# A hybrid decoder layer on 8 cores: background cache copies in pieces of about 4 KB instead of 64 KB

## The chip, the cores and the metric

The kernel runs on the 8 cores of one Trainium2 chip, each core with its own share of the work and no exchange between them. The metric is the time in microseconds of the slowest core. Cores 0 to 3 are one die, cores 4 to 7 the other.

## What is computed

One inference step of one decoder layer for two groups of tokens: a prompt of 2 x 8192 tokens and 128 samples of 8 new tokens each. Cut to what matters here:

```python
def _sample_layer(x, cache_a, caches_b, w_in, b_in, ...):
    qa, ka, va, za, qb, kb, vb, zb, ga, gb = _in_proj(x, w_in, b_in)
    kv_a = jnp.concatenate([cache_a, jnp.stack([ka, va], axis=2)], axis=1)
    oa, _ = _gathered_attention(qa, kv_a[:, :, 0], kv_a[:, :, 1], ...)
    states = [kv_a[:, -ca:]]
    for (win, dil), cache, q, k, v in zip(B_PAIRS, caches_b, qb, kb, vb):
        kv = jnp.concatenate([cache, jnp.stack([k, v], axis=2)], axis=1)
        ...
        states.append(kv[:, -cb:])
    ob = _combine_dilations(outs, lses)
    y = _out_proj(x, oa, ob, za, zb, ga, gb, w_br_a, w_br_b, w_out, ln_g, ln_b)
    return y, states
```

Mixer A is attention with a window of 128 and sinks; mixer B has three head groups B0, B1, B2 with windows of 128, 512 and 2048 and dilations 1, 4 and 16. The window buffers of the samples are part of the output: the old cache moved up by 8 rows, with 8 new rows at its end. So nearly the whole cache, 89 MB on each core, is copied from one place in HBM to another, and no engine computes on it.

## The kernel before, in words

**Work and order.** Each core has 2048 prompt tokens, a halo for the windows, and 16 samples. Tokens are handled in tiles of 128. A planner (`make_plan`, line 74) writes out by hand one order of steps that all five engines follow: projections of a tile (P), gate projections (Z, Z2), rotary (R), transposes (T), scores (QK), probabilities times values (PV), the samples' attention over the cache (CQ, CP, with loads CL), loads of weights (W) and of tiles of X (X). The groups follow one another: B2, B1, B0, then A, whose stage lies roughly between 650 and 1030 us. Then comes the output stage (`pe_output`, `act_output`, `dve_output`, `pool_output`), 33 items over 16 chunks of 128 output columns: the merge gates by a Strassen-like scheme of seven products (M1 to M7), four branch products (MA1, MA2, MB1, MB2) and, once per chunk, the samples' part (S). The results go to HBM as m_s, and the last stage, from about 1670 us, multiplies them by w_out and normalises.

**Queues.** GpSimd issues on q0 the loads that cast float32 to bfloat16: X tiles (line 1379), weights (`w_part`, line 1376; w_za are the gate weights of mixer A, read by TensorE in line 666), the caches of the samples in the form that TensorE needs (cbk, line 1405; read in line 752), and per chunk of the output stage rawa, rawb and yw (`load_raw` and `load_yw`, lines 1455, 1456 and 1460). rawa and rawb are loaded when the S product of the chunk before is done, and VectorE forms combinations of them for the next chunk (line 1243; the tiles are named ct and cd in the rows); yw is loaded when the last product of a chunk is done, and S of the next chunk (line 831) reads it. SyncE issues on q1: X tiles saved and loaded again (xs), state stores, m_s, and the output. ScalarE issues on q10 only the cache copies.

**The copies.** `bg_big` holds 64 copies of 510 rows of cache B2 (1020 KB each) and 16 of 504 rows of B1 (1008 KB); `bg_small` holds 16 copies of 120 rows of B0 (240 KB) and 16 of A (120 KB). `bg_copy` (line 558) issues one, as a single DMA that the hardware splits over 16 DMA engines: 16 contiguous pieces of 65,280 bytes, 64,512, 15,360 or 7,680. In the stage of mixer A ScalarE issues a large copy at every fourth piece of the projections and a small one two pieces later (lines 916 to 921); in the output stage it issues one or two ahead of each item, from the third chunk on (line 990):

```python
                    if a0 + 10 <= piece < a1 - 24:
                        if piece % 4 == 0 and big:
                            bg_copy(e, big.pop(0))
                        if piece % 4 == 2 and small:
                            bg_copy(e, small.pop(0))
```

The only wait for the copies is the last instruction of ScalarE's program (`bg_done`, line 1019).

Of the kernel before, what the change touches and what calls it, by code (L numbers as in the profile page):

```python
# [317 lines left out]
def build_program():  # L318
    nc = bass.Bass("TRN2", target_bir_lowering=False)

    def din(name, shape, dt=F32):
        return nc.dram_tensor(name, shape, dt, kind="ExternalInput").ap()

    def dout(name, shape, dt=F32):
        return nc.dram_tensor(name, shape, dt, kind="ExternalOutput").ap()
# [18 lines left out]
    cache = {"A": din("cache_a", [NSAMP, 128, 256]), "B0": din("cache_b0", [NSAMP, 128, 512]),  # L344
             "B1": din("cache_b1", [NSAMP, 512, 512]), "B2": din("cache_b2", [NSAMP, 2048, 512])}
# [4 lines left out]
    sst = {"A": dout("sst_a", [NSAMP, 128, 256]), "B0": dout("sst_b0", [NSAMP, 128, 512]),  # L350
           "B1": dout("sst_b1", [NSAMP, 512, 512]), "B2": dout("sst_b2", [NSAMP, 2048, 512])}
# [10 lines left out]
    def sem(name):  # L362
        return top.enter_context(nc.semaphore(name))
# [4 lines left out]
    with top:  # L368
# [122 lines left out]
        bg_done = sem("bg_done")  # L491
# [65 lines left out]

        def bg_copy(e, c):
            nm, s, r0, n = c
            e.dma_start(out=sst[nm][s, r0 - 8:r0 - 8 + n, :], in_=cache[nm][s, r0:r0 + n, :]).then_inc(bg_done, 16)  # L560

        def qbd_of(g, e2=None):

# [344 lines left out]
        def act_attention(e):  # L908
# [3 lines left out]
            for st in steps:  # L912
                t, op = st["t"], st["op"]
                g, n = t["g"], t["n"]
                if op in ("P", "Z", "Z2"):
                    piece = st["i"]
# [5 lines that stand above are left out]
# [66 lines left out]
        def act_output(e, big):  # L988
            for it in items:
                q, c, b = it["q"], it["c"], it["bank"]  # L990
                for _ in range(0 if not 2 <= it["l"] < 16 else 2 if it["p"] == 0 else 1 + (it["l"] % 3 > 0)):
                    if big:
                        bg_copy(e, big.pop(0))
                for nm, dst, old in (("M5", gB[0], "T1"), ("M2", gA[1], "T2"), ("M1", gA[0], "T1")):
                    e.wait_ge(g_full, it["full"][nm])
                    if q:
                        e.wait_ge(m_rdy, it["m_before"][old])
                    else:
                        e.wait_ge(y_done, n_y)
                    e.activation(out=dst[:], in_=b[nm][:], func=AF.Copy).then_inc(copied, 1)  # L1000
                for nm, v, col in (("C12", gB[0], 28), ("C21", gA[1], 12), ("C11", gA[0], 12), ("C22", gB[1], 28)):
                    e.wait_ge(g_sum, it["sum"][nm])
                    e.activation(out=v[:], in_=v[:], func=AF.Sigmoid, bias=bfm[:, col + c:col + c + 1]).then_inc(sig_rdy, 1)  # L1003
                if it["samp"]:
                    e.wait_ge(g_full, it["full"]["S"])
                    if it["s_no"]:
                        e.wait_ge(gated, s_items[it["s_no"] - 1]["gated"]["S"])
                    for j, col in enumerate((12, 28)):
                        cols = slice(128 * j, 128 * j + 128)
                        e.activation(out=sS[:, cols], in_=b["S"][:, cols], func=AF.Sigmoid, bias=bfm[:, col + c:col + c + 1]).then_inc(sig_rdy, 1)  # L1010
# [856 lines left out]
```

## Time and profile before

| | |
|---|---|
| Median of 3 runs | 1929.0 us (1925.98 to 1935.94) |
| The profiled execution, its own time | 1920.25 us |
| Its span on the slowest core (core 3) | 1918.5 us |
| Spans of the other cores | 1881.4 to 1915.5 us |
| TensorE busy on core 3 | 1821.9 us of the span |
| Other engines on core 3 | VectorE 1035.1, ScalarE 611.7, GpSimd 569.6 us |
| Moved by DMA on core 3 | 311.56 MB in 83,722 packets |

The rows below are of core 3, where nothing else is said. A busy row gives the share of time in which an engine works; a row of waits gives how long an engine stood idle until a certain other instruction or DMA was done. q0, q1 and q10 are the DMA queues of GpSimd, SyncE and ScalarE. The times from issue to landing of a DMA contain its wait in the queue.

### The profile page before, as it was taken

To read this page: it belongs to the slowest core of one execution; us is meant where nothing else is said; L and a number is where in the kernel's file an instruction comes from. 1 tells how busy PE (TensorE), PEld (TensorE's weight loads), DVE (VectorE), ACT (ScalarE), POOL (GpSimd) and SP (SyncE) were. 2 spreads that over 40 slices of the span, in tenths; PEclk is the share of its full clock that TensorE was granted. 3 is DMA by queue.
4 is the path that set the end of the run, shared out by engine and by line. 5 is a ranking of instruction groups with operands and counts; after the bars stand their busy time and mean duration, and the time that the engine had idled before them with its cause. 6 is when DMAs were issued, how large, how long until landed. Compare 5 with 4: busy or idle time off the path is not lost.

```text
span 1918.5 us, 34412 instructions; the slowest of 8 cores (1881.4 to 1918.5 us)
## 1 busy us (share of the span) xinstructions
PE 1821.9 (95%) x11498; PEld 942.7 (49%) x11498; DVE 1035.1 (54%) x1683; ACT 611.7 (32%) x928; POOL 569.6 (30%) x1206
## 2 busy tenths in 40 slices
PE   5899989999999979999998899999999999999997
PEld 1344444456665645555554444544454444444443
DVE  1445445554666535556667754444444443349877
ACT  0343332223544435565556322222222222100000
POOL 3565546654444432222222112111221212100000
PEclk9999999999999989999999999999999999999999
DMA  9998768998798898875645555655666566998722
GB/s 158 146 158 145 134 128 151 171 167 185 157 177 159 154 160 187 172 168 159 168 120 169 135 140 157 160 157 140 177 149 160 155 149 141 208 279 266 263 77 88
DMA packets 83722, 311.56 MB, mean 162 GB/s; under 512 B 22496, under 2 KB 36320, under 8 KB 74464
## 3 DMA queue, kind: packets, MB, share of 16 engines
q0 software_dynamic: 34848, 123.92, 39.8%
q10 hardware_dynamic: 3584, 89.27, 17.1%
q1 hardware_dynamic: 45120, 96.18, 15.5%
q8 instruction: 98, 1.61, 0.4%
q14 instruction: 72, 0.59, 0.1%
HBM read 388.80 MB, written 133.69 MB: 272 GB/s over the span
## 4 chain that ended last, share of the span: by engine, by line
PE 74%; DMA 13%; DVE 4%; ACT 3%; issue 3%; another core or an unknown queue 1%; POOL 1%; ACTq 0%; DVEq 0%; SPq 0%; POOLq 0%
PE p_acc L653 25%; PE p_g L793 15%; PE p_o L868 11%; PE p_g L816 7%; PE p_acc L675 6%; DMA rawb<-wch 3%; DMA xT<-xt 2%; DMA yw<-wch 2%; PE p_g L831 2%; DMA cbk<-ck_b 2%; DMA w<-w_za 2%; PE p_st L716 2%; PE p_tr L702 1%; DMA biasQ<-bias_b 1%
## 5 line engine op out<-in xcount | busy, mean ns | idle before, releaser
L653 PE MATMUL p_acc<-w,xT 128*128 128x512 bf16 (+1 forms) x2800 | 632.8, 373 | 32.1 <-DMA w<-w_b2kv 16.2
L653 PEld LDWEIGHTS p_acc<-w,xT 128*128 128x128 bf16 x2800 | 261.1, 99 | 301.4 <-issue 70.5
L868 PE MATMUL p_o<-wo,mT 128*128 128x512 bf16 x1088 | 236.8, 381 | 2.6 <-DVE hs L1334 2.6
L957 ACT ACTIVATE PT<-p_st 128x1024 bf16<-128x1024 f32 x165 | 168.1, 1019 | 173.3 <-PE p_st L716 109.7
L1090 DVE TENSOR_TENSOR PT<-PT,maskt 128x1024 bf16<-128x1024 bf16 x165 | 119.1, 722 | 120.0 <-ACT PT L957 118.4
L675 PE MATMUL p_acc<-xT,w 128*128 128x256 bf16 x1536 | 183.4, 274 | 0.0
L793 PE MATMUL p_g<-xx,ct 128*128 128x512 bf16 x768 | 176.2, 379 | 1.3 <-DVE gb_t L1308 0.8
L1487 POOL TENSOR_TENSOR mo<-ga_t,gb_t 128x512 bf16<-128x512 f32 x64 | 83.0, 1303 | 315.9 <-DVE gb_t L1308 281.2
L868 PEld LDWEIGHTS p_o<-wo,mT 128*128 128x128 bf16 x1088 | 106.9, 98 | 132.4 <-issue 5.2
L675 PEld LDWEIGHTS p_acc<-xT,w 128*128 128x128 bf16 x1536 | 146.0, 98 | 27.2 <-issue 9.6
L793 PEld LDWEIGHTS p_g<-xx,ct 128*128 128x128 bf16 x768 | 74.7, 98 | 93.2 <-issue 4.3
L793 PE MATMUL p_g<-xx,rawa 128*128 128x512 bf16 x512 | 117.7, 383 | 0.0
L793 PE MATMUL p_g<-xa,cd 128*128 128x512 bf16 x512 | 117.6, 382 | 0.0
L1056 DVE TENSOR_TENSOR kvf<-p_acc,biasKV 128x512 f32<-128x512 f32 (+1 forms) x90 | 57.2, 635 | 107.3 <-PE p_acc L653 76.1
L1263 DVE TENSOR_TENSOR gb_t<-p_g,gb_t 128x512 f32<-128x512 f32 x32 | 22.1, 690 | 163.2 <-PE p_g L793 163.2
L939 ACT ACTIVATE qT<-p_tr 128x512 bf16<-128x512 f32 x85 | 51.2, 603 | 144.8 <-PE p_tr L702 144.7
L1379 POOL DMA_DIRECT2D xT<-xt x73 | 40.9, 561 | 155.7 <-PE p_acc L653 140.9
L1056 DVE TENSOR_TENSOR qf<-p_acc,biasQ 128x512 f32<-128x512 f32 x85 | 58.5, 689 | 47.9 <-PE p_acc L653 44.4
L1003 ACT ACTIVATE ga_t<-ga_t,bfm_sb 128x512 f32<-128x512 f32 x64 | 46.2, 722 | 110.4 <-DVE ga_t L1272 76.7
L793 PEld LDWEIGHTS p_g<-xx,rawa 128*128 128x128 bf16 x512 | 50.2, 98 | 61.6 <-issue 2.3
L793 PEld LDWEIGHTS p_g<-xa,cd 128*128 128x128 bf16 x512 | 50.1, 98 | 61.2 <-issue 2.0
L1420 POOL CAST qkb<-kvf 128x256 bf16<-128x256 f32 (+1 forms) x90 | 35.2, 391 | 149.9 <-PE p_tr L702 142.7
(157 smaller groups left out, 2515.0 us busy)
## 6 DMA issues: line engine op xcount, KB each, us to landing
sst_b<-cache_b ACTq DMA_DIRECT2D x64, 1020.0 KB, 8.3
xT<-xt POOLq DMA_DIRECT2D x73, 512.0 KB, 10.8
hs<-xo SPq DMA_DIRECT2D x17, 1024.0 KB, 9.0
cbk<-ck_b POOLq DMA_DIRECT2D x16, 1024.0 KB, 11.1
y<-hs SPq DMA_DIRECT2D x16, 1024.0 KB, 8.7
sst_b<-cache_b ACTq DMA_DIRECT2D x16, 1008.0 KB, 8.7
xs<-xT SPq DMA_DIRECT2D x17, 512.0 KB, 9.0
xT<-xs SPq DMA_DIRECT2D x17, 512.0 KB, 7.9
```

The source lines that it names most:

```text
L653: mm = e.matmul(p_acc[st["bank"]][:, 0:st["w"]], lhsT=xT[n % 4][:, k, :], rhs=wslot[st["slot"]][:, k, 0:st["w"]], start=(k == 0), stop=(k ...
L675: mm = e.matmul(p_acc[st["bank"]][:, j * 256:(j + 1) * 256], lhsT=wslot[st["slot"]][:, k, cw * 128:(cw + 1) * 128], rhs=xall[:, s0:s0 + 2, ...
L793: mm = e.matmul(it["bank"][nm][:], lhsT=w[:, k, :], rhs=xp[p][src][:, :, k, :], start=(k == 0 and nm not in ("M7", "M6")), stop=(k == 7), ...
L816: mm = e.matmul(it["bank"][nm][:], lhsT=yw[:, k + (0 if a else 8), :], rhs=y, start=(k == 0), stop=(k == (7 if a else 3)))
L868: mm = e.matmul(po[b][:], lhsT=mT[n % 2][:, k, tl * 128:(tl + 1) * 128], rhs=wo[cg][:, k, :], start=(k == 0), stop=(k == 15))
L939: e.activation(out=qT[:, st["j0"] // 4, t["fi"] % 2], in_=p_tr[:].rearrange("p (a b) -> p a b", a=4), func=AF.Copy).then_inc(tr_free, 1)
L957: e.activation(out=PT[st["u"] % 2][:], in_=p_st[:], func=AF.Exp, scale=SCALE).then_inc(exped, 1)
L1003: e.activation(out=v[:], in_=v[:], func=AF.Sigmoid, bias=bfm[:, col + c:col + c + 1]).then_inc(sig_rdy, 1)
L1056: e.tensor_tensor(out=dst, in0=p_acc[st["bank"]][:, 0:st["w"]], in1=bias, op=ALU.add).then_inc(acc_free[st["bank"]], 1)
L1090: e.tensor_tensor(out=pt, in0=pt, in1=m, op=ALU.mult).then_inc(masked, 1)
L1379: e.dma_start(out=xT[t["n"] % 4], in_=xt_d[t["ti"]]).then_inc(x_in[t["n"] % 4], 16)
L1487: e.tensor_tensor(out=mo[r % 3][:], in0=gA[i][:], in1=gB[i][:], op=ALU.add).then_inc(m_rdy, 1)
```

## The change

The same copies are issued at the same places in the same order, but each is written with an outer dimension of 16, a middle one, and an innermost contiguous run of 1020, 1008 or 960 float32 values. Piece number 16a + b is the a-th piece of the b-th of the 16 parts. For 510 or 504 rows there are 256 pieces, for the 120 rows of B0 64, and for those of A 32.

```diff
         def bg_copy(e, c):
             nm, s, r0, n = c
-            e.dma_start(out=sst[nm][s, r0 - 8:r0 - 8 + n, :], in_=cache[nm][s, r0:r0 + n, :]).then_inc(bg_done, 16)
+            d = sst[nm].shape[2]
+            parts = 16 * (n * d // 16 // 960 if n == 120 else 16)
+            o, i = (v.rearrange("n d -> (n d)").rearrange("(a b c) -> b a c", b=16, c=n * d // parts)
+                    for v in (sst[nm][s, r0 - 8:r0 - 8 + n, :], cache[nm][s, r0:r0 + n, :]))
+            e.dma_start(out=o, in_=i).then_inc(bg_done, 16)
```

## Rows read from the trace of the kernel before

**Rows 1.** The cores: span and mean granted TensorE clock of each

```profile
core 2: 1881.4 us, clock 0.993
core 3: 1918.5 us, clock 0.984
```

**Rows 2.** The page, busy time of each engine, share of the span, instructions

```profile
PE 1821.9 (95%) x11498; PEld 942.7 (49%) x11498; DVE 1035.1 (54%) x1683; ACT 611.7 (32%) x928; POOL 569.6 (30%) x1206
```

**Rows 3.** Busy by stretch, core 3: length, PE, PEld, DVE, ACT, POOL, clock, DMA share, GB/s

```profile
681.00:1010.00 329.00, 306.09 (x2311) 181.65 (x2309) 182.90 (x402) 171.81 (x290) 92.49 (x196) 0.98 0.72 159
```

**Rows 4.** The same view for core 2

```profile
681.00:1010.00 329.00, 318.50 (x2424) 188.94 (x2424) 195.45 (x424) 184.42 (x310) 98.67 (x203) 1.00 0.70 159
```

**Rows 5.** Waits of TensorE, 681 to 1010 us: us in total, times, longest

```profile
PE p_acc L666 <- DMA w<-w_za: 10.4, 2, 10.1
...
PE p_cu L752 <- DMA cbk<-ck_b: 2.8, 2, 1.5
```

**Rows 6.** Waits of TensorE, 1050 to 1670 us

```profile
PE p_g L831 <- DMA yw<-wch: 6.4, 4, 2.8
```

**Rows 7.** Waits of TensorE on core 0, 681 to 1670 us

```profile
PE p_cu L752 <- DMA cbk<-ck_b: 11.8, 3, 5.0
```

**Rows 8.** The chain that ended last, in order of time: start, length, what

```profile
681.91 30.71 DMA w<-w_za
...
782.06 23.28 DMA cbk<-ck_b
...
1356.64 17.37 DMA rawb<-wch
1382.82 7.92 DMA yw<-wch
```

**Rows 9.** DMA queues, 681.9 to 712.6 us: packets, MB, share of 16 engines

```profile
q0 software_dynamic: 728, 2.13, 60.5%
q10 hardware_dynamic: 160, 2.83, 40.8%
```

**Rows 10.** DMA queues, 692 to 697 us

```profile
q10 hardware_dynamic: 13, 0.78, 74.9%
q0 software_dynamic: 15, 0.06, 11.1%
```

**Rows 11.** DMA queues, 1378 to 1386 us

```profile
q10 hardware_dynamic: 53, 2.09, 77.8%
```

**Rows 12.** DMA queues, 1357 to 1367 us

```profile
q10 hardware_dynamic: 48, 2.09, 82.9%
```

**Rows 13.** DMA queues, 947 to 951 us

```profile
q10 hardware_dynamic: 48, 0.12, 9.5%
```

**Rows 14.** DMA queues, 953 to 960 us

```profile
q10 hardware_dynamic: 48, 0.12, 9.2%
```

**Rows 15.** DMA queues, 1029 to 1044 us

```profile
q1 hardware_dynamic: 3238, 4.57, 94.5%
```

**Rows 16.** DMA queues, 681 to 1010 us

```profile
q10 hardware_dynamic: 1920, 36.99, 44.5%
q0 software_dynamic: 5382, 6.45, 16.3%
q1 hardware_dynamic: 8240, 8.42, 10.5%
```

**Rows 17.** Busy by stretch, core 3, 706 to 716.3 us

```profile
706.00:716.30 10.30, 3.54 (x35) 2.94 (x36) 0.00 (x0) 0.55 (x1) 0.89 (x2) 0.51 0.78 96
```

**Rows 18.** Issues of the copies by ScalarE: ns min/median/max, first and last

```profile
L560 ACTq DMA_DIRECT2D sst_b<-cache_b x96: 517/517/1836, 681.3 to 1602.2; - x96
```

**Rows 19.** SyncE in order of time: start, length, instruction

```profile
1028.51 1.02 SPq L1607 DMA_DIRECT2D xa<-xs  x2
1029.58 1.19 SPq L1607 DMA_DIRECT2D xx<-xs  x2
1030.87 2.95 SPq L1574 DMA_DIRECT2D pst_a<-kvf  x1
```

**Rows 20.** Waits of ScalarE over the span

```profile
ACT gb_t L1000 <- PE p_g L793: 123.5, 21, 6.3
```

**Rows 21.** Issues of the w_za loads on core 2: ns, first and last start

```profile
L1376 POOL DMA_DIRECT2D w<-w_za x8: 537/554/602, 648.6 to 672.9; - x8
```

## The prediction

> **What bounds the kernel now.** I read the cores first. The time is that of the slowest core, core 3, at 1918.5 us; its neighbour core 2 runs the same program in 1881.4 us [rows 1]. On core 3 TensorE is busy 95% of the span [rows 2], so the matmuls set the time and a change of transfers can only give back, or add, stalls of TensorE. Next the busy time by stage: between 681 and 1010 us, the stage of mixer A in which the copies begin, TensorE of core 3 works 306.1 of 329 us, that of core 2 318.5 us [rows 3, 4]. So some 12 us of the 37 us between the two are lost there. The waits of TensorE name what for: 10.4 us for the weights w_za and 2.8 us for cbk in this stage, 6.4 us for yw in the output stage [rows 5, 6], all loads that GpSimd issues on q0; core 0 waits 11.8 us for cbk after 681 us [rows 7].
>
> Is it the copies that make them late? The last w_za load is issued at 681.91 us and takes 30.71 us [rows 8]. In these 30.7 us the copies' queue (q10) took 40.8% of the 16 DMA engines and q0 60.5% [rows 9]: all engines were full. And they did not share evenly: from 692 to 697 us q10 held 74.9% and q0, with w_za still to come, 11.1% and 0.06 MB [rows 10]. A copy of 1020 KB is 16 packets of 65,280 bytes, one on each engine. Two copies took 77.8% of 8 us, 3.1 us each, or 82.9% of 10 us, 4.1 us each, where something else pressed on the memory [rows 11, 12]; 3.1 to 4.1 us is then the time for which an engine serves nothing else. The Trainium skill (DMA: Bandwidth & Descriptors, Queues, rings and completion order) says that an engine goes round its queues and changes only after a whole packet. By that rule a short load behind a copy waits out the whole 65,280 bytes, and the rows from 692 to 697 us agree.
>
> **The change part by part.** It moves the same bytes with as many instructions (112), issued at the same places. Each large copy becomes 256 pieces of 4,080 bytes (4,032 for B1), 16 on each engine; the small ones become 64 or 32 pieces of 3,840 bytes. Nothing is added to any engine's instruction list, and nobody waits for a copy until the end of ScalarE's program. There are three things to price.
>
> (1) The price of a piece. No row shows an HBM to HBM packet of 4 KB. If only bytes count, it is 3.1 us / 16 = 194 ns. The nearest rows for the kind of transfer are the 120 KB copies, 16 packets of 7,680 bytes: 9.5% of 4 us = 0.38 us, and 9.2% of 7 us = 0.64 us [rows 13, 14]. A large copy is 8.5 times as many bytes, so at these prices 3.2 or 5.5 us, 1.04 to 1.76 times the 3.1 us. Nearest in piece size are the loads of X from xs before the output stage, in rows of 2 KB: 4.57 MB in 94.5% of 15 us [rows 15], 3.2 us for the bytes of a copy. The two low values agree, so I take 3.4 us a copy, 1.1 times, or 214 ns a piece; the range keeps 1.0 and 1.76. By the Trainium skill (DMA: Bandwidth & Descriptors, Why small descriptors are slow) a packet costs about 3 cycles beside one for each 32 bytes, some 2% of a piece; an estimate by that alone would be 3.2 us a copy and a sum better by 1 us. At 1.1 times, q10's share between 681 and 1010 us goes from 44.5% to 49%, and the engines from 71% to 76% with q0 and q1 [rows 16]: still room.
>
> (2) Loads that collide with a copy.
> - w_za. q0 used 60.5% of 30.7 us, 18.6 us for 728 packets, 16 at a time: 409 ns each [rows 9]. With one packet of each queue in turn, the copies get at most 214/(214+409) = 34% while q0 has work, and copies come often enough to use that. Then w_za is there after 18.6/0.66 = 28 us in the place of 30.7: **-2 us** (I shorten 2.5, as turns are not exact). The cover here is thin: the engines are full, and order alone makes no time. Bounds: if the copies were put off altogether, the stall of 10.1 us goes, with the half clock behind it (granted clock 0.51, the level of 1.2 GHz, for 10.3 us with 3.54 us of busy time, so 1.8 us [rows 17]): -12 us. If a piece costs 1.76 times (341 ns), the share is 45% and w_za takes 34 us: +3 us.
> - cbk. The load issued at 782.06 us took 23.28 us for 128 KB [rows 8]. It has 8 packets per engine. In turn with pieces of 214 ns its own queue is delayed by 8 x 0.21 = 1.7 us, not by one or two packets of 3 to 4 us and those of other loads behind them. TensorE waits 2.8 us for cbk in this stage on core 3 [rows 5], so **-2 us** here (bounds 0 and -2.8); on core 0 I expect some -7 of 11.8 us.
> - yw and rawb, the output stage. rawb is issued at 1356.64 us while two copies run, and lands after 17.37 us; yw, issued at 1382.82 us behind two more, after 7.92 us [rows 8]. While both were queued q10 held 82.9% of the engines [rows 12]. In turns rawb loses at most a third of its time to copies, so it lands some 4 us earlier, and yw 2 us. VectorE, which waits for rawb, then comes on time, and GpSimd issues yw earlier. Of the 6.4 us of waits for yw [rows 6] I take **-5 us**, and -2 us for the short stalls and a drop of clock that follow from them (bounds 0 and -9 together). What was hidden stays hidden: the copies end later by this, and nobody waits for them.
>
> (3) The issue on ScalarE. A copy is issued in 0.52 us; one took 1.84 [rows 18]. The nearest row for a queue that fills is an SP transfer of 128 KB behind four of 1 MB with 512 pieces each: 2.95 us [rows 19]. Two copies in a row make 512 pieces, a quarter of those, so I take 0. Were it 2.4 us more each time, the output stage has cover: ScalarE idles 123.5 us in 21 waits, 5.9 us each, before the copy of M5 out of PSUM [rows 20]. In the mixer A stage it would delay the exp of one score block, up to 5 us in all. Bound: +5 us.
>
> Sum for core 3: -2 - 2 - 5 - 2 = **-11 us**: 1918.5 becomes 1907.5, and the profiled execution 1909 in the place of 1920.25, as 1.75 us lie around the span. That execution was 9 us below the median of the three runs, 1929.0; against the median the forecast is **1918 us**. No other core should overtake: core 0 gains at cbk what core 3 gains elsewhere.
>
> **The rivals.**
> - *The pair evens out.* Core 2 issues its last w_za load at 672.9 us [rows 21], core 3 at 681.91 [rows 8], just as its copies begin: 9 us behind, and 37 at the end. If the packets of 65,280 bytes are what turns a small lag into a large one, because one core's loads wait while both cores copy, then nearly all the loss after 681 us goes: w_za 10, its clock 2, cbk 2, yw 6, clock and small stalls 3 = -23 us, **1906 us**. For it: 12 of the 37 us stand in one stage [rows 3, 4]. Against: full engines. Chance 0.17.
> - *It is work, not order.* The loads are late because engines and memory have too many bytes to move at once, whichever goes first; or an engine already alternates in shares that don't depend on packet size; or the pieces are joined again and nothing changes. w_za's rows (100% full) speak for it, the 74.9% against 11.1% from 692 to 697 us against it. Then -3 us at most, **1926 us**. Chance 0.28.
> - *Pieces are dear (slower).* Starts at multiples of 4,080 bytes are cut unevenly in memory, and a piece has a cost of its own. Place: 681 to 1010 us. With q0 and q1 at 26.8% [rows 16], the engines are full when 44.5% x f = 73.2%, f = 1.64; at 1.76 the excess is 5% of 329 us = 17 us. Half of it would fall on the copies themselves, half on loads; with +3 for w_za, and +3 instead of -7 in the output stage, +14 us: **1943 us**. For it: 0.64 us for 120 KB. Against: 0.38 us for the same, and rows of 2 KB at full rate. The Trainium skill (DMA: Bandwidth & Descriptors, Rules for kernel authors) asks to join small transfers into large ones; that rule would point this way, though the transfer here stays one of 1 MB. Chance 0.13.
>
> **How the numbers follow.** The forecast has 0.42, its own range 1908 to 1927. I count as no change what lies within 0.5%, 9.6 us, about what a measurement of this kernel can tell. The forecast of -11 lies close to that edge: of its 0.42 I put 0.28 as faster, 0.14 as the same. The evened pair adds 0.17 and a lucky part of the work case 0.02 to faster: 0.47. Same: 0.14 + 0.26 = 0.40. Slower: 0.13. The range runs from 1900, under the evened pair, to 1938; it leaves out most of the dear pieces and little else.
>
> **What would show it.** In the changed profile q10 has some 24,000 packets (22,016 pieces and 1,792 closing ones), and between 681 and 1010 us about 49% of the engines; over 70% there means dear pieces. q0 should never stand at a tenth while q10 works. The last w_za load lands in 27 to 30 us, no cbk load after 750 us takes over 12, a rawb load issued under copies lands in 13 us or so, not 17, and TensorE's waits for yw are under 2 us. The copy's issue stays below 0.65 us. The prediction is wrong if q10's share there grows by half, if ScalarE's issues stretch, or if w_za comes as late as before and the time with it.

## The result and the profile after

The changed kernel is **slower: ratio 1.0128 to the kernel before, 95% interval 1.0087 to 1.0169**; medians of six runs each 1949.36 and 1925.93 us. Ratios and intervals use only runs in which no die ran at a lower clock; one run of the changed kernel (2118.64 us) falls out by this. The forecast was 1918 us, the range 1900 to 1938; it stood on the 1929.0 us of three runs, so as a ratio it was 0.994. The slowest core of the profiled execution is now core 4. The cores view (span, mean granted clock) shows that the loss lies on nearly all cores, while core 3, the slowest before, is now the fastest. Which core is slowest is not fixed: in the five runs that count it is 4, 5, 6, 3 and 7.

```profile
core 0: 1937.8 us, clock 0.984
core 1: 1933.5 us, clock 0.982
core 2: 1934.1 us, clock 0.982
core 3: 1901.5 us, clock 0.988
core 4: 1945.6 us, clock 0.981
```

The same view of DMA queues as [rows 16], 681 to 1010 us (packets, MB, share of 16 engines), core 4:

```profile
q10 hardware_dynamic: 10112, 36.99, 58.2%
q0 software_dynamic: 5356, 6.41, 15.5%
q1 hardware_dynamic: 8219, 8.40, 12.0%
```

The same 36.99 MB of copies took 44.5% of the engines and take 58.2%. I call **price** the engine time for 1.0448 MB, the bytes of one large copy: share x length of the stretch x 1.0448 / MB. Here it is 0.582 x 329 x 1.0448 / 36.99 = 5.41 us, against 4.14. It is the time for which the packets occupy the engines, and with it whatever they wait for there; the experiments show that it changes with the place of the copies too. I worked it out for each core; the means of eight cores are in the table of the experiments: 4.14 to 5.49 us in the stage of mixer A, 3.31 to 4.09 us in the output stage (1110 to 1640 us). In the kernels of that table single cores lie up to 0.3 us from the mean, so small differences between kernels are not safe.

Waits of TensorE (us in total, times, longest) from 681 to 1030 us, then from 1070 to 1690 us, core 4:

```profile
PE p_cu L756 <- DMA cbk<-ck_b: 8.7, 3, 3.6
...
PE p_acc L670 <- DMA w<-w_za: 2.3, 1, 2.3
```

```profile
PE p_g L835 <- DMA yw<-wch: 22.9, 10, 4.0
PE p_g L797 <- DVE ga_t L1286: 3.3, 4, 1.3
PE p_g L835 <- DVE ga_t L1276: 2.6, 1, 2.6
PE p_g L797 <- DVE gb_t L1312: 2.3, 4, 0.6
```

The wait for w_za fell from 10.4 to 2.3 us [rows 5]; that for yw rose from 6.4 to 22.9 [rows 6]. On cores 0, 1, 2, 6 and 7 the wait for yw is 19 to 28 us too, on cores 3 and 5 it is 12 and 16.

Where the time goes can be read from a stretch that begins and ends with the same work, from the yw load issued at 1120 us to the one fourteen chunks later. These are its rows (length, busy time of PE, PEld, DVE, ACT, POOL, then clock, DMA share, GB/s), core 3 of the kernel before and core 4 of the changed one:

```profile
1120.40:1646.20 525.80, 520.50 (x2857) 254.29 (x2856) 230.44 (x364) 139.72 (x225) 99.45 (x114) 1.00 0.63 156
```

```profile
1120.10:1674.50 554.40, 525.86 (x2830) 258.87 (x2857) 230.00 (x364) 139.71 (x225) 99.56 (x114) 0.98 0.67 150
```

Both kernels are level at 1120 us, and the stretch is 28.6 us longer, as much as the whole span (27.1 us). In it the waits for yw grew from 4.0 to 20.9 us, those for VectorE from 0.8 to 5.6, and TensorE's busy time for the same work by 5.4 us, as its clock fell.

The chain that ended last shows one place of a late yw:

```profile
1247.22 11.51 DMA yw<-wch
1258.73 0.14 issue
1258.87 3.26 PE p_g L835 x32
```

TensorE had worked 0.82 us of the 4.8 us before 1258.8 us; behind the stall its clock is near the lower level, 1.2 GHz:

```profile
1258.80:1262.00 3.20, 3.13 (x33) 3.17 (x34) 0.00 (x0) 0.00 (x0) 0.00 (x0) 0.55 0.00 0
```

ScalarE issues two copies from 1242.89 us, 4 us ahead of this load. The DMA queues from 1247.8 to 1252.8 us, with yw issued at 1247.22:

```profile
q10 hardware_dynamic: 259, 0.99, 99.7%
q1 hardware_dynamic: 7, 0.01, 0.6%
```

q0 has no row: not one packet of yw moved in 5 us, though q10's packets are now of 4 KB. This is not one odd place. Over all yw loads issued between 1110 and 1640 us, q0's first packet came 2 to 7 us after the issue, mostly 4 to 6. It was much the same in the kernel before, 3 to 5 us in 13 of 14 cases, with packets of 65,280 bytes; and where no copy stands ahead (e7 below), it came after 1 to 3 us. The first 3 us behind the yw loads issued at 1382.82 us in the kernel before, and at 1383.14 us in e7:

```profile
q10 hardware_dynamic: 32, 1.04, 103.3%
```

```profile
q0 software_dynamic: 57, 0.18, 53.6%
q1 hardware_dynamic: 144, 0.13, 13.2%
```

And from 692 to 697 us, the stretch of [rows 10], where q0 was already at work when a copy came:

```profile
q0 software_dynamic: 112, 0.39, 69.4%
q10 hardware_dynamic: 88, 0.35, 38.0%
```

There the turns are close to what I had forecast (34% for the copies at most), where q10 had held 74.9% and q0 11.1%. But the cbk load issued 1 us behind the last w_za gained nothing by it. It is now what TensorE waits for:

```profile
683.23 30.27 DMA cbk<-ck_b
```

The issue on ScalarE takes 578 ns, not 517 [rows 18]:

```profile
L564 ACTq DMA_DIRECT2D sst_b<-cache_b x96: 578/578/1150, 681.6 to 1632.6; - x96
```

### The profile page after: what moved, and what is told of

It is laid out like the page before. It is cut to its first block, busy times and chain, and to the rows that moved or that the text cites. A ratio compares the mean times of both kernels' runs of the same rounds, so it can differ in the third digit from the quotient of the medians.

```text
span 1945.6 us, 34271 instructions; the slowest of 8 cores (1901.5 to 1945.6 us)
## 1 busy us (share of the span) xinstructions
PE 1817.4 (93%) x11357; PEld 947.0 (49%) x11498; DVE 1033.6 (53%) x1683; ACT 610.8 (31%) x928; POOL 569.8 (29%) x1206
## 3 DMA queue, kind: packets, MB, share of 16 engines
q1 hardware_dynamic: 45120, 96.18, 15.7%
## 4 chain that ended last, share of the span: by engine, by line
PE 70%; DMA 16%; DVE 4%; issue 3%; ACT 3%; POOL 2%; another core or an unknown queue 1%; ACTq 0%; DVEq 0%; POOLq 0%; SPq 0%
PE p_acc L657 24%; PE p_g L797 11%; PE p_o L872 11%; PE p_g L820 6%; PE p_acc L679 6%; DMA yw<-wch 6%; DMA cbk<-ck_b 3%; DMA rawb<-wch 3%; DMA xT<-xt 2%; PE p_g L835 2%; PE p_st L720 1%; PE p_tr L706 1%; DMA biasQ<-bias_b 1%; POOL mo L1491 1%
## 5 line engine op out<-in xcount | busy, mean ns | idle before, releaser
L657 PE MATMUL p_acc<-w,xT 128*128 128x512 bf16 (+1 forms) x2713 | 616.6, 372 | 39.9 <-DMA w<-w_b2kv 17.5
## 6 DMA issues: line engine op xcount, KB each, us to landing
hs<-xo SPq DMA_DIRECT2D x17, 1024.0 KB, 10.4
```

Source lines behind the costliest of these rows:

```text
L657: mm = e.matmul(p_acc[st["bank"]][:, 0:st["w"]], lhsT=xT[n % 4][:, k, :], rhs=wslot[st["slot"]][:, k, 0:st["w"]], start=(k == 0), stop=(k ...
```

## Experiments

Prices are means of eight cores by the view above, yw is TensorE's wait for it from 1070 to 1690 us on the slowest core, and the ratio is to the kernel before on the same chip, with its interval. The piece size and the multiple are those of the 64 copies of B2. The 16 copies of B1, a third of those in the output stage, are in pieces of 4032 bytes (multiples of 64) except in the first row (64,512 bytes) and in e1 (4608 bytes, multiples of 256).

| Kernel | Starts at multiples of | Price, mixer A | Price, output | yw | Ratio |
|---|---|---|---|---|---|
| before, 65,280 B | 256 | 4.14 | 3.31 | 6.4 | 1 |
| changed, 4080 B | 16 | 5.49 | 4.09 | 22.9 | 1.0128 (1.0087-1.0169) |
| e1, 4352 B | 256 | 4.72 | 3.51 | 5.1 | 0.9948 (0.9906-0.9989) |
| e10 and e5, 5440 B | 64 | 4.78 | 3.78 | 20.6 | 0.9977 (0.9924-1.003) |
| e6, 8160 B | 32 | 4.53 | 3.63 | 14.7 | 1.0039 (1.0008-1.007) |
| e9, 4080 B, own stretch | 16 | 5.54 | 4.43 | 24.6 | one run, 1946.06 us |

### Where a piece begins: e1_aligned

```diff
-            parts = 16 * (n * d // 16 // 960 if n == 120 else 16)
+            parts = 16 * {120: n * d // 16 // 960, 504: 14, 510: 15}[n]
```

> Large copies in 15 pieces of 4352 bytes on each engine (B1: 14 of 4608) in the place of 16 of 4080 (4032), so that every piece starts at a multiple of 256 bytes; all else as in the changed kernel. The copies now cost 5.4 us each in the mixer A stage (59.6% of 320 us for 36.76 MB) and 4.3 us in the output stage (39.5% of 530 us for 51.32 MB), against 4.1 and 3.6 before. Theory 1, uneven starts make a piece dear: the price falls back to 4.1 to 4.4 and 3.6 to 3.8 us, q10 to 46 to 48% and 34 to 35%, TensorE's waits for yw from 23 to under 10 us, the time to 0.995 to 1.003 of the kernel before. Rival, size or the order of the pieces: the price stays within 5% of the changed kernel's, and the time at 1.010 to 1.016.

It is faster than the kernel before. The DMA queues of its slowest core (core 2), from 681 to 1010 and from 1110 to 1640 us, and its wait for yw:

```profile
q10 hardware_dynamic: 9632, 36.99, 47.5%
...
q10 hardware_dynamic: 12450, 51.54, 31.7%
```

```profile
PE p_g L835 <- DMA yw<-wch: 5.1, 6, 2.4
```

9,632 packets in the place of 10,112, yet 47.5% in the place of 58.2%. So most of the surcharge is not that pieces are small but that they begin (and so end) at odd places; start and end can't be told apart here, as each piece begins where another ends. On this core the share in mixer A's stage is as theory 1 expected and that in the output stage below it (34 to 35% expected); the mean price in mixer A's stage (4.72) came down by only 57% of the surcharge, so a rest of 14% over 4.14 goes with the small size.

### Which stage pays: e3_stage_a and e4_stage_out

The pieces in one stage only, and 65,280 bytes in the other (the diff is e3; e4 has `if state["a"]` there):

```diff
+        state = dict(a=True)
         def bg_copy(e, c):
             nm, s, r0, n = c
+            if not state["a"]:
+                e.dma_start(out=sst[nm][s, r0 - 8:r0 - 8 + n, :], in_=cache[nm][s, r0:r0 + n, :]).then_inc(bg_done, 16)
+                return
...
         def act_output(e, big):
+            state["a"] = False
```

> Small pieces only for the copies issued in the stage of mixer A; in the output stage 16 pieces of 65,280 bytes as before. Theory, the loss is made in the output stage, where a yw load that is issued behind two copies has to wait until they are done and these now take longer: this kernel is at 0.996 to 1.004, its waits for yw at 3 to 9 us. Rival, the fuller engines in mixer A's stage (59.6% instead of 45.5% for the copies) make the loss: 1.008 to 1.015, and waits of cbk and w_za grow.

> The opposite: 16 pieces of 65,280 bytes in the stage of mixer A, small pieces in the output stage. Theory, loss in the output stage: 1.008 to 1.016, waits for yw 17 to 25 us. Rival, loss in mixer A's stage: 0.996 to 1.004 and waits for yw under 10 us. The two kernels together should give the whole 1.013 if the parts add.

e3 is at 1.0000 (0.9965 to 1.0034), e4 at 1.0148 (1.0128 to 1.0168). The waits for yw on their slowest cores, e3 and then e4:

```profile
PE p_g L840 <- DMA yw<-wch: 4.1, 2, 2.3
```

```profile
PE p_g L840 <- DMA yw<-wch: 32.4, 11, 5.3
```

The loss is made in the output stage, all of it within the intervals; the 32.4 us of waits in e4 are more than the 17 to 25 I expected. In mixer A's stage q10 held 57.1% of the engines in e3 (core 7) and it cost nothing: what w_za gained by turns (2.9 us of waits in the place of 10.4) and what cbk lost (10.7 in the place of 2.8) come out even.

### How even a start has to be: e5_mult64, e10_mult64_again and e6_mult32

Only the number of pieces of B2's copies changes: 12 (5440 bytes, the diff) or 8 (8160, e6).

```diff
-            parts = 16 * (n * d // 16 // 960 if n == 120 else 16)
+            parts = 16 * {120: n * d // 16 // 960, 504: 16, 510: 12}[n]
```

> Large copies of B2 in 12 pieces of 5440 bytes on each engine, so that pieces start at multiples of 64 bytes but mostly not of 256 (B1 stays at 4032 bytes, 63 x 64). With starts at multiples of 256 a copy cost 4.4 us in mixer A's stage and 3.4 in the output stage (1.0448 MB by the queue's shares), with starts at multiples of 16 it cost 5.4 and 4.3. Theory 1a, what is dear is a piece that begins or ends inside 64 bytes: the price is 4.2 to 4.6 and 3.3 to 3.7 us, TensorE's waits for yw 3 to 10 us, time 0.992 to 1.001. Theory 1b, the starts must be multiples of 256: 5.0 to 5.5 and 3.9 to 4.3 us, time 1.006 to 1.015.

> The kernel with 12 pieces of 5440 bytes once more, for a profile that is not disturbed: its fast runs were at 0.998 (0.992 to 1.003). Theory 1a, only cuts inside 64 bytes cost: 4.2 to 4.6 us a copy in mixer A's stage, 3.3 to 3.7 in the output stage. Theory 1b, multiples of 256 are wanted: 5.0 to 5.5 and 3.9 to 4.3 us.

> Large copies of B2 in 8 pieces of 8160 bytes on each engine: starts at multiples of 32 bytes, every other one inside 64 bytes, and half as many cuts as in the changed kernel. If uneven cuts are what costs, and each costs the same, half of the surcharge stays or a quarter, since only every other cut is inside 64 bytes: 4.5 to 4.9 us in mixer A's stage, 3.5 to 3.9 in the output stage, time 0.998 to 1.008. Rival, number of pieces alone (a size of 8 KB is cheap whatever its start): 4.1 to 4.4 and 3.3 to 3.6 us. Rival, an uneven start slows the whole piece: 5.2 to 5.5 and 4.1 to 4.4 us, 1.008 to 1.016.

Price and wait of this kernel were read in e10, the ratio in e5. The two don't stand for the same time: e10 is one run of 1940.25 us, and the runs behind e5's ratio lie between 1905.73 and 1933.92 us. With 12 pieces at multiples of 64 the price is 4.78 and 3.78: in mixer A's stage that of multiples of 256 (4.72), in the output stage above it (3.51), though there are fewer pieces. Neither 1a nor 1b holds as stated, and the output stage also contains B1's copies, which e1 changed and these kernels didn't. e6 has the lowest mean price of the small ones in mixer A's stage (4.53; its cores from 4.37 to 4.69, those of e1 from 4.41 to 4.88) and is still slower than e1, as was expected if every uneven cut costs. This suggests that the number of pieces and their starts both count, and doesn't separate them: these kernels differ in size as well, and the intervals of e5 and e1 overlap. Which multiple suffices stays open.

### Side by side, or each engine its own stretch: e9_own_stretch

The even and the odd pieces of each engine's stretch go as two DMAs. The diff is against the changed kernel; the copies of 120 rows stay as they are there. A form with a single DMA (e2) gave no result.

```diff
-            o, i = (v.rearrange("n d -> (n d)").rearrange("(a b c) -> b a c", b=16, c=n * d // parts)
+            o, i = (v.rearrange("n d -> (n d)").rearrange("(b a h c) -> h b a c", b=16, h=2, c=n * d // 256)
...
-            e.dma_start(out=o, in_=i).then_inc(bg_done, 16)
+            for h in range(2):
+                e.dma_start(out=o[h], in_=i[h]).then_inc(bg_done, 16)
```

> Pieces of 4080 (4032) bytes, but each engine stays in its own stretch of 65,280 bytes: a large copy is issued as two DMAs, the even and the odd pieces of every stretch. Starts are as uneven as in the changed kernel, yet a cut now lies between two pieces of the same engine. Theory, two engines meet in the same 256 bytes at the same time: the price falls from 5.4 and 4.3 us a copy to under 4.6 and 3.8. Rival, the uneven start itself costs: 5.2 to 5.6 and 4.0 to 4.5 us, and a time of 1940 us or more. The second issue adds 0.6 us on ScalarE for each copy.

The queues of core 5, 681 to 1010 and 1110 to 1640 us:

```profile
q10 hardware_dynamic: 10592, 36.99, 59.5%
...
q10 hardware_dynamic: 14319, 51.77, 43.5%
```

The price does not fall (5.54 and 4.43), so it is not that 16 engines work in the same 64 KB. The uneven cut itself costs.

### The place of the copies: e7_moved_64k, e8_moved_aligned, e11_moved_4080, e12_later_start

```diff
             for it in items:
                 q, c, b = it["q"], it["c"], it["bank"]
-                for _ in range(0 if not 2 <= it["l"] < 16 else 2 if it["p"] == 0 else 1 + (it["l"] % 3 > 0)):
-                    if big:
-                        bg_copy(e, big.pop(0))
                 for nm, dst, old in (("M5", gB[0], "T1"), ("M2", gA[1], "T2"), ("M1", gA[0], "T1")):
...
                     e.activation(out=dst[:], in_=b[nm][:], func=AF.Copy).then_inc(copied, 1)
+                for _ in range(0 if not 2 <= it["l"] < 16 else 2 if it["p"] == 0 else 1 + (it["l"] % 3 > 0)):
+                    if big:
+                        bg_copy(e, big.pop(0))
```

e7 has pieces of 65,280 bytes, e8 those of e1, e11 those of the changed kernel. e12 is e8 with the first copy at `a0 + 22` in the place of `a0 + 10`, and `1 <= it["l"]`.

> The kernel before, 65,280-byte pieces, with the output stage's copies issued by ScalarE behind the three copies M5, M2, M1 out of PSUM, not ahead of them: about 5 us later in an item with yw, about 10 us later in the other, so that yw and rawa, rawb are in the queue first. Theory, a load issued behind copies waits until they are done, whatever their size, so the place decides: TensorE's waits for yw fall from 4 to 7 us to under 2 us, rawb lands in 8 to 12 us in the place of 16, time 0.992 to 0.998. Rival, the loads are late because of all the bytes: waits as before and 0.998 to 1.004.

> The changed kernel, pieces of 4080 bytes, with the output stage's copies issued behind M5, M2 and M1. Theory, dear pieces cost time only because yw, rawa and rawb stand behind them: though a copy still costs 4.1 to 4.6 us in the output stage, waits for yw fall from 23 to under 5 us and the time to 0.992 to 1.002 of the kernel before. Rival, the engines and the memory are simply too full with dear pieces: waits for yw stay over 12 us and the time over 1.006.

> The same move with pieces of 4352 bytes at multiples of 256. If both effects add, 0.985 to 0.993, with waits for yw under 2 us and w_za under 2 us. If small aligned pieces help only by what the move gives as well, the time is that of the moved kernel with large pieces, within 0.3%.

> The fastest so far (moved, pieces at multiples of 256 bytes) with the first copies issued 12 pieces of the projections later, when w_za has landed, and the copies left over issued from the second chunk on. The stalls for w_za and for the first cbk loads should go on every core: 0.983 to 0.990 if that is still on the path of the slowest core, within 0.2% of the moved and aligned kernel (0.990) if it is not.

| Kernel | Ratio | Interval |
|---|---|---|
| e7, moved, 65,280 B | 0.9936 | 0.9910 to 0.9963 |
| e11, moved, 4080 B | 0.9980 | 0.9956 to 1.0004 |
| e8, moved, 4352 B | 0.9898 | 0.9837 to 0.9960 |
| e12, moved, 4352 B, later start | 0.9882 | 0.9825 to 0.9939 |

e7, core 1: the DMA issues from 1110 to 1640 us (KB each, median us to landing). rawb lands in 9.6 us, not 16.6 as in the same view of before, and TensorE waits for yw once, 2.2 us:

```profile
rawa<-wch POOLq DMA_DIRECT2D x14, 512.0 KB, 6.3
rawb<-wch POOLq DMA_DIRECT2D x14, 512.0 KB, 9.6
yw<-wch POOLq DMA_DIRECT2D x14, 384.0 KB, 7.6
```

e11, core 6: the queues from 1110 to 1640 us, and the wait for yw:

```profile
q10 hardware_dynamic: 13642, 52.15, 48.9%
```

```profile
PE p_g L835 <- DMA yw<-wch: 3.2, 1, 3.2
```

This is the test that ties both halves together: the copies of e11 take more of the engines than in the changed kernel (48.9% against 39.5%), but yw, rawa and rawb are in the queue before them, the wait is 3.2 us and not 22.9, and 1.0128 becomes 0.998. (Cores 2 and 4 still have one wait for yw of 8.3 and 9.9 us.) So a dear copy costs time mostly through the load that stands behind it. Not only: with the same place of the copies, pieces of 65,280 bytes are at 0.9936 and even small ones at 0.9898, and where the 0.4 to 0.8% between these and e11 arise was not tried. On one chip all runs of e8 (1902.31 to 1907.70 us) are below all of e7 (1908.62 to 1915.38 us).

The move also changes the price itself. In the output stage, by the mean of eight cores, it is 5.46 us in e11 where the changed kernel has 4.09, 3.99 in e7 where the kernel before has 3.31, and 3.85 in e8 against 3.51 in e1, each pair with the same pieces. I had expected 4.1 to 4.6 us for e11. What the engines wait for when copies follow the loads so closely is open; that the time fell all the same makes the point the stronger. e12 put the first stalls right (TensorE's only DMA wait from 681 to 1010 us is 0.6 us for cbk) but its interval lies over e8's: not told apart.

### All copies away: e13_no_copies

```diff
-            e.dma_start(out=o, in_=i).then_inc(bg_done, 16)
+            pass
```

This kernel leaves out the copies, and ScalarE's wait for them at its end.

> All 112 cache copies left out, so the sample window buffers hold only their 8 new rows. What this gains is all that any form or place of the copies could give. Theory, copies cost only the waits of loads that stand behind them and what follows from these: the slowest core loses its 20 to 26 us of waits for w_za, cbk and yw after 681 us, time 0.980 to 0.989, so that the moved and aligned kernel (0.990) has nearly all of it. Rival, copies also slow the loads through the memory that two cores share: under 0.978.

Ratio 0.9862 (0.9801 to 0.9923), so the rival (under 0.978) is out. TensorE still waits 3.2 us for yw once on the slowest core (core 5). The interval takes in e8 and e12, so these have most, perhaps all, of what the copies cost.

## Why the prediction was wrong

- **The price of a piece is the term that was mis-sized.** I took 1.1 times (3.4 us for 3.1, 214 ns a piece); measured are 1.33 times in mixer A's stage and 1.24 in the output stage, inside my bounds of 1.0 to 1.76. I took the low end because two rows agreed [rows 13, 15], but both are of pieces that start at multiples of 256 bytes (7,680 bytes) or are not HBM to HBM. The starts at multiples of 16 bytes stood in my rival as a half sentence without a price of their own. q10's share between 681 and 1010 us became 58.2%, where I had 49.
- **"In turns rawb loses at most a third of its time to copies, and yw 2 us" is the step that failed.** Turns came where I worked them out, at w_za: q10 at 38.0% beside q0, the largest landing 22.5 us in the place of 30.7, the stall 2.3 us and not the 8 I expected. They did not come in time for a load that is issued once the copies are in the queue: 99.7% for q10 over 5 us, and q0's first packet mostly 4 to 6 us after the issue, no earlier than with large packets. rawb landed in 15.7 us (median) in the place of 16.6, not in 13. So for yw small pieces brought nothing, and their price came on top: +16.5 us of waits on the slowest core where I had -5. The short stalls and the fall of the clock, which I had at -2 us, came to +10 (4.8 of waits for VectorE, 5.4 more of busy time). The Trainium skill (DMA: Bandwidth & Descriptors, Queues, rings and completion order) has an engine go round its queues by packets; the trace agrees from 692 to 697 us and differs from 1247.8 to 1252.8 us, if yw's packets were ready as early as in e7 (1 to 3 us after the issue). So that rule alone does not give the time of a load that comes second. Why such a load waits was not tried and stays open.
- **cbk** was to give 2 us and took 8.7 instead of 2.8 in mixer A's stage, as copies fill more of the engines there (the reason is argued, not shown). Core 0, where I had -7 of 11.8 us, went to 6.8. With w_za's gain this comes out at zero (e3).
- **The rival "pieces are dear"** had the right sign, cause and nearly the size (1943), but the wrong place: I put its loss into engines that fill up between 681 and 1010 us (from a factor 1.64 on), and gave it a chance of 0.13. In that stage the engines were busy 86% of the time on core 4 (58.2, 15.5 and 12.0%), on no core over 92%, and e3 shows no loss there; the loss is in the output stage, where a chunk of 37 us has two loads behind two copies each time.
- **The evened pair** did not come with the change: its cores end 29 to 50 us apart. Its premise has something in it. Without copies (e13) the cores end 11 to 18 us apart, in the runs of the kernel before on the same chip 31 to 53. In e1 the profiled run shows it (1887.9 to 1905.5 us), but in its other runs the cores lie up to 39 us apart.
- **The issue on ScalarE**: 0 forecast, 0.06 us each measured, with no effect that the waits show.

## What to carry to other kernels

Before you cut a background transfer into pieces, work out the address of each cut: 4352 bytes at multiples of 256 and 4080 bytes at multiples of 16 differ by 1.8% of this kernel's time. And look at who is in the queue first: a load that the path needs, issued 4 us behind two background copies, here waited for most of their time with pieces of 4 KB as with 64 KB. Moving the copies behind the load gave by itself (0.9936) as much as the best piece size (0.9948), and both together 0.9898. A price taken from rows of another shape should keep its upper end until something rules it out.

## What the runs showed of the hardware

- An HBM to HBM copy in pieces of 4080 bytes at multiples of 16 bytes takes 16% more engine time than in pieces of 4352 bytes at multiples of 256 (5.49 against 4.72 us, and 4.09 against 3.51), and no less when the neighbouring piece is the same engine's (5.54 and 4.43). The Trainium skill (DMA: Bandwidth & Descriptors, How a descriptor splits into AXI transactions) counts the bytes fetched from the 256-byte boundary below an uneven start; an estimate from that count is some 3% for a piece of this size. The runs agree with its direction, and show five times as much.
- Small pieces at even starts cost 14% more engine time than 65,280 bytes in mixer A's stage (4.72 against 4.14 us) and 6% in the output stage (3.51 against 3.31), where the cores of the two kernels overlap.
- Two queues share an engine in turns when the second comes as the first is at work with short packets (q0 69.4%, q10 38.0%); a load of GpSimd that came 4 us behind 512 pieces of ScalarE's got nothing for 5 us, and behind 32 packets of 65,280 bytes nothing for 3.
- The same pieces occupied the engines for longer when they followed the loads closely: 5.46 us a copy in e11, 4.09 in the changed kernel.
- Behind a stall in which TensorE worked 0.82 of 4.8 us, its granted clock was 0.55 for 3.2 us.
